# A decoder layer on eight cores: one attention loop over two chunks, and another order for what fills it

**Trace summary.** The page is one execution under the profiler, slowest core; times in us unless marked ns, Lnnn a source line. Parts: engine busy times, 40 slices in busy tenths (PEclk is TensorE's granted clock), DMA queues, the critical chain, the costliest instruction groups (busy, mean ns, idle before and its releaser), DMA issues.

```text
span 1972.5 us, 33058 instructions; the slowest of 8 cores (1958.6 to 1972.5 us)
## 1 busy us (share of the span) xinstructions
PE 1752.3 (89%) x10830; PEld 874.0 (44%) x10830; DVE 859.6 (44%) x1276; ACT 658.2 (33%) x1089; POOL 314.3 (16%) x253
## 2 busy tenths in 40 slices
PE   2786877778888894899999999989999999999999
PEld 0332333244455563455555555545444444444444
DVE  1555547657776651443334245334323233232230
ACT  2433442235455552343234225324303112121120
POOL 1433437543432410000001000000000000000000
PEclk9998989989899965899999999999999999999999
DMA  8444877844745607357456446535556665566553
GB/s 181 139 136 92 156 120 151 212 120 105 179 105 127 156 18 222 126 188 220 131 196 203 151 145 202 165 111 174 179 179 199 192 215 179 169 212 190 174 153 119
DMA packets 173875, 315.11 MB, mean 160 GB/s; under 512 B 35200, under 2 KB 79360, under 8 KB 170576
## 3 DMA queue, kind: packets, MB, share of 16 engines
q1 hardware_dynamic: 170288, 289.39, 48.0%
q0 software_dynamic: 2256, 23.25, 8.6%
q10 hardware_dynamic: 1168, 0.36, 0.1%
HBM read 291.04 MB, written 64.01 MB: 180 GB/s over the span
## 4 chain that ended last, share of the span: by engine, by line
PE 77%; DVE 7%; DMA 6%; issue 4%; SPq 3%; ACT 2%; POOL 1%; DVEq 0%; ACTq 0%; POOLq 0%
PE ps L805 23%; PE ps L814 23%; PE ps L710 9%; PE ps L751 7%; PE ps L790 6%; PE ps L775 3%; DMA arena<-fd 2%; DVE arena L928 2%; DVE arena L1013 2%; PE ps L779 2%; PE ps L781 2%; DMA poolw<-pool_w 1%; DMA arena<-xT 1%; SPq L1178 1%; PE ps L695 1%
## 5 line engine op out<-in xcount | busy, mean ns | idle before, releaser
L814 PE MATMUL ps<-arena 128*128 128x512 bf16 x2048 | 463.9, 380 | 0.0
L805 PE MATMUL ps<-arena 128*128 128x512 bf16 x2048 | 458.5, 380 | 0.0
L710 PE MATMUL ps<-arena 128*128 128x512 bf16 x1312 | 334.8, 406 | 32.7 <-DVE arena L928 19.9
L1013 DVE TENSOR_TENSOR arena<-arena 128x512 bf16<-128x512 bf16 x384 | 222.2, 589 | 263.2 <-ACT arena L881 260.8
L881 ACT ACTIVATE arena<-ps 128x512 bf16<-128x512 f32 x384 | 225.2, 594 | 246.5 <-PE ps L751 242.5
L814 PEld LDWEIGHTS ps<-arena 128*128 128x128 bf16 x2048 | 195.1, 98 | 235.9 <-issue 7.0
L805 PEld LDWEIGHTS ps<-arena 128*128 128x128 bf16 x2048 | 193.8, 98 | 233.0 <-issue 6.1
L1039 DVE TENSOR_TENSOR arena<-arena 128x512 bf16<-128x512 f32 x256 | 178.0, 695 | 270.9 <-ACT arena L912 270.9
L912 ACT ACTIVATE arena<-ps 128x512 f32<-128x512 f32 x256 | 152.9, 597 | 358.4 <-PE ps L805 355.9
L710 PEld LDWEIGHTS ps<-arena 128*128 128x128 bf16 x1312 | 129.8, 103 | 210.2 <-issue 90.5
L751 PE MATMUL ps<-arena 64*128 64x128 bf16 x1536 | 196.2, 255 | 20.9 <-DMA arena<-qsc 11.4
(11 more groups left out here) (66 smaller groups left out, 1092.5 us busy)
## 6 DMA issues: line engine op xcount, KB each, us to landing
arena<-wup_bf SPq DMA_DIRECT2D x256, 256.0 KB, 3.2
arena<-wdn_bf SPq DMA_DIRECT2D x256, 256.0 KB, 2.8
arena<-xT SPq DMA_DIRECT2D x48, 512.0 KB, 5.7
arena<-wo_bf SPq DMA_DIRECT2D x64, 256.0 KB, 3.3
arena<-xT SPq DMA_DIRECT2D x8, 2048.0 KB, 9.3
out<-arena SPq DMA_DIRECT2D x64, 256.0 KB, 2.1
arena<-vsc SPq DMA_DIRECT2D x72, 192.0 KB, 5.2
arena<-vsc SPq DMA_DIRECT2D x16, 768.0 KB, 9.7
```

Of the source, the lines that this page charges most:

```text
L710: t = e.matmul(bank(k["bank"]), lhsT=lhsT, rhs=rhs, start=kt == 0, stop=kt == 7)
L805: t = e.matmul(bank(k["bank"]), lhsT=wring[k["wt"] % NW][:, j, :], rhs=cT[:, j, :], start=j == 0, stop=j == 7)
L814: t = e.matmul(bank(k["bank"]), lhsT=wring[k["wt"] % NW][:, j, :], rhs=ffT[:, 8 * q + j, :], start=q + j == 0, stop=q == 3 and j == 7)
L1013: e.tensor_tensor(out=PT[i % 3].rearrange("p (a b) -> p a b", a=2), in0=PTr[i % 3].rearrange("p (a b) -> p a b", a=2), in1=bass.AP(tab.ten ...
```

**Starting point.**

| | before |
|---|---|
| time, median of 3 | 1976.59 us (lowest 1976.15) |
| the profiled execution, its own time | 1974.09 us |
| its span (slowest core, 5) | 1972.5 us |
| spans of the 8 cores | 1958.6 to 1972.5 us |
| busy PE, DVE, ACT, POOL | 1752.3, 859.6, 658.2, 314.3 us |
| share of PE in the chain that ended last | 77% |

**Reference program.**

```python
def reference(x, ...):
    a = rms_norm(x, mix_norm_g)
    proj = a @ w_in                        # 1024 -> u | q | k | v, 512 each
    y_pool = multiscale_pool_mixer(u)      # trailing means over 2/4/8/16 tokens, minus the token,
                                           # then a 128x128 map per group and a scale
    y_attn = dilated_attention_mixer(q, k, v)   # 8 heads, patterns (128,1), (512,4), (2048,16),
                                           # combined by their softmax denominators
    h = x + concat([y_pool, y_attn]) @ w_out
    c = rms_norm(h, mlp_norm_g)
    return h + square(relu(c @ w_up)) @ w_down  # 1024 -> 4096 -> 1024
```

**Change tried.** The two calls of `attention` become one over 384 units, and every piece of fill carries the number of the unit ahead of which it goes. Blocks 10 and 11 are projected without their pooled part u (order q, k, v); their eight u groups follow, four at units 174 to 182 and four at 193 to 205. From unit 182 on the loads of the second chunk may be asked for; at 189 SyncE waits for the projections so far and asks for the first 14 weight tiles and the residual; at 213 it waits for all of the projection phase and asks for the mixed tile; MLP items go in from 215 to 386. In memory the weight ring moves to the space of the q, k and v weights, cT over that of the u weights, and the first hT buffer ends below aT, so that the early loads touch nothing that the u groups need.

```diff
--- before.py
+++ after.py
@@ -215,12 +215,15 @@
 
 
 OWN_ORDER = "u0 q0 u1 u2 q1 u3 v0 q2 v1 q3 v2 k0 v3 k1 k2 k3".split()
+QKV_ORDER = "q0 k0 v0 q1 k1 v1 q2 k2 v2 q3 k3 v3".split()
+U_ORDER = "u0 u1 u2 u3".split()
 HALO_ORDER = "v0 k0 v1 k1 v2 k2 v3 k3".split()
 
 
-def block_thunks(P, pend, b, sq_next):
-
-    order = OWN_ORDER if b >= 4 else (["u0", "u1", "u2", "u3"] if b == 3 else []) + HALO_ORDER
+def block_thunks(P, pend, b, sq_next, order=None):
+
+    if order is None:
+        order = OWN_ORDER if b >= 4 else (["u0", "u1", "u2", "u3"] if b == 3 else []) + HALO_ORDER
     n = len(order)
     at = {}
 
@@ -243,6 +246,8 @@
         tick(pend)
         if i == n - 1:
             P.n["mm_end%d" % b] = P.total["mm"]
+    if order[0] == "u0" and b > 9:
+        at.clear()
     return [lambda i=i: thunk(i) for i in range(n)]
 
 
@@ -321,41 +326,31 @@
              "sq_q sq_k k_bones k_rs z_mul zst0 zst1 zst2 vst").split()
 
 
-def attention(P, c, loads, fill, lead, start, last, conv_at):
-
-    n = 8 * 24
-    base = (c - 1) * n
-    pend = []
-    filled = 0
-    joined = False
-
-    def fill_to(want):
-        nonlocal filled
-        while filled < want:
-            fill[filled]()
-            filled += 1
-
-    fill_to(lead)
+def attention(P, pend, loads, fill, conv_at):
+
+    n = 2 * 8 * 24
+    fill = list(fill)
     for idx in range(n + 2):
         if idx < n:
-            i = base + idx
+            i = idx
             H, s = i // 24, i % 24
             p, g, blocks = UNITS[s]
-            j, hh = (H % 8) // 2, H % 2
+            c, j, hh = 1 + H // 8, (H % 8) // 2, H % 2
             bank = 2 + i % 2
             use = P.bump("mb%d" % bank)
             P.bump("sc")
             P.bump("p_mul")
             P.add("S", c=c, i=i, H=H, s=s, p=p, blocks=blocks, j=j, hh=hh, bank=bank, use=use)
-        fill_to(min(last, lead + int((last - lead) * max(0, idx + 1 - start) / (n - start))))
+        while fill and fill[0][0] <= idx:
+            fill.pop(0)[1]()
         if idx in conv_at:
             convert(P)
         tick(pend)
         if idx >= 2:
-            i = base + idx - 2
+            i = idx - 2
             H, s = i // 24, i % 24
             p, g, blocks = UNITS[s]
-            j, hh = (H % 8) // 2, H % 2
+            c, j, hh = 1 + H // 8, (H % 8) // 2, H % 2
             P.bump("pv")
             P.add("PV", c=c, i=i, H=H, s=s, p=p, blocks=blocks, j=j, hh=hh)
             if s >= 8 and s % 4 == 3:
@@ -363,22 +358,23 @@
                 P.bump("o_cp")
                 P.add("ON", H=H, hh=hh, g=g, i=i, on=on, pair=H // 2)
                 if hh:
-                    def ex(H=H, g=g, on=on):
+                    def ex(H=H, j=j, c=c, g=g, on=on):
                         y = P.bump("o_ex")
                         P.bump("y_mul")
                         P.bump("yst%d" % (y % 2), 16)
-                        P.add("OY", pair=H // 2, j=(H % 8) // 2, c=c, g=g, y=y, on=on)
+                        P.add("OY", pair=H // 2, j=j, c=c, g=g, y=y, on=on)
                     pend.append([2, ex])
-            for ld in [x for x in loads if x[0] <= i + 1 and (x[2]["c"] <= c or filled == len(fill))]:
+            for ld in [x for x in loads if x[0] <= i + 1 and (x[2]["c"] == 1 or P.n.get("kv_end"))]:
                 loads.remove(ld)
                 emit_load(P, ld[1], ld[2])
-        if c == 1 and filled == len(fill) and not joined:
-            joined = True
-            P.join(PROJ_SEMS)
-            first_weights(P)
-    for _ in range(2):
+    while pend:
         tick(pend)
-    fill_to(len(fill))
+    assert not fill
+
+
+def spread(fill, start, end):
+
+    return [(start + int((end - start) * i / len(fill)), f) for i, f in enumerate(fill)]
 
 
 
@@ -497,15 +493,30 @@
         loads.remove(ld)
         emit_load(P, ld[1], ld[2])
     P.banks = [b for b in P.banks if b < 2]
-    fill = [t for b in range(8, 12) for t in block_thunks(P, pend, b, "pool")]
-    fill += [lambda: tick(pend) for _ in range(12)]
-    attention(P, 1, loads, fill, 16, 0, len(fill), tuple(range(10, 150, 14)))
-    load_mix(P, 0)
-    load_resid(P, 0)
-    fill = [lambda it=it: mlp_item(P, it) for it in ITEMS]
-    attention(P, 2, loads, fill[:ITEMS.index(("u", 3, 20, 0))], 0, 10, ITEMS.index(("u", 3, 20, 0)), ())
+    def kv_end():
+        P.n["kv_end"] = 1
+
+    def early():
+        P.add("EARLY", mm=P.total["mm"], x_on=P.total["x_on"], x_norm=P.total["x_norm"])
+        first_weights(P)
+        load_resid(P, 0)
+
+    def joined():
+        while pend:
+            tick(pend)
+        P.join(PROJ_SEMS)
+        load_mix(P, 0)
+
+    proj = [t for b in range(8, 12) for t in block_thunks(P, pend, b, "pool", QKV_ORDER if b > 9 else None)]
+    for t in proj[:16]:
+        t()
+    late = [t for b in (10, 11) for t in block_thunks(P, pend, b, "pool", U_ORDER)]
+    items = [lambda it=it: mlp_item(P, it) for it in ITEMS]
+    cut = ITEMS.index(("u", 3, 20, 0))
+    fill = spread(proj[16:], 0, 174) + spread(late[:4], 174, 182) + [(182, kv_end), (189, early)] + spread(late[4:], 193, 205) + [(213, joined)] + spread(items[:cut], 215, 386)
+    attention(P, pend, loads, fill, tuple(range(10, 150, 14)))
     P.banks += [2, 3]
-    for t in fill[ITEMS.index(("u", 3, 20, 0)):]:
+    for t in items[cut:]:
         t()
     return P
 
@@ -587,6 +598,7 @@
     xst = [A.take(4096, F32) for _ in range(4)]
     xsq = [A.take(2048) for _ in range(4)]
     rstd = A.take(2048, F32)
+    AT_START = A.at
     aT = [A.take(8192).rearrange("p (k t) -> p k t", k=8) for _ in range(2)]
     raw = [A.take(2048, F32) for _ in range(3)]
     sq = [A.take(1024) for _ in range(2)]
@@ -625,10 +637,12 @@
     jxF = T.take(512, F32)
 
     C = Carver()
+    cT = C.take(8192).rearrange("p (k t) -> p k t", k=8)
     wring = [C.take(2048).rearrange("p (k c) -> p k c", k=8) for _ in range(NW)]
-    cT = C.take(8192).rearrange("p (k t) -> p k t", k=8)
+    hT = [C.take(16384, F32).rearrange("p (m t) -> p m t", m=8)]
+    assert C.at <= AT_START
+    hT.append(C.take(16384, F32).rearrange("p (m t) -> p m t", m=8))
     ffT = C.take(32768).rearrange("p (f t) -> p f t", f=32)
-    hT = [C.take(16384, F32).rearrange("p (m t) -> p m t", m=8) for _ in range(2)]
     mixb = C.take(8192).rearrange("p (k t) -> p k t", k=8)
     rl = [C.take(2048, F32) for _ in range(2)]
     rstc = C.take(2048, F32)
@@ -1182,6 +1196,10 @@
                 ew.wait_ge(S["y_mul"], y + 1)
                 t0 = (c - 1) * CH + g * 512
                 e.dma_start(out=mixs[4 + j, :, t0:t0 + 512], in_=ys[y % 2]).then_inc(S["yst%d" % (y % 2)], 16)
+            elif kind == "EARLY":
+                ew.wait_ge(S["mm"], k["mm"])
+                ew.wait_ge(S["x_on"], k["x_on"])
+                ew.wait_ge(S["x_norm"], k["x_norm"])
             elif kind == "JOIN":
                 for n, v in k["totals"].items():
                     ew.wait_ge(S[n], v)
```

**Forecast.** PE work was taken to bound the kernel almost everywhere, except where the change acts, with about 32 us of waits on PE's path. Terms -25 +4 -9 = -30 us, from 1976.6 to about 1947, 8 in 10 between 1922 and 1966.

**Outcome.** Slower: a run takes 3.6% more time than it did.

| | before | after |
|---|---|---|
| time, median | 1977.07 us | 2048.29 us |
| ratio, 95% interval | | 1.0361 [1.0337, 1.0384] |
| the profiled execution's slowest core, its span | 1972.5 us | 2046.2 us (core 7) |
| mean granted clock of the eight cores | 0.943 to 0.949 | 0.912 to 0.920 |
| busy PE | 1752.3 us | 1812.5 us |

The change made the kernel 71 us slower (0.0361 x 1977), where 30 us less had been forecast. The medians are of all executions, and the ratios leave out the few in which one half of the chip was disturbed (here one of four of each kernel, 2209.68 and 2181.59 us).

A forecast was written before the change was run, and what follows sets the result against it.

The forecast's parts named there:

- 182 units at an estimated 1.70: First-chunk attention with thinner projection fill: 182 units at 1.70 us each, 310 us, against 1.9 us each before.
- The old stretch: Filled attention units before the change: 154 units from about 405 to 704 us, 1.9 us each.
- The 33 units behind it: Nearly bare units after unit 182, with four groups in them, probably at the low clock: 50 us.
- 25 us net: Between fill and MLP: earlier loads remove 32 us of waits, 7 us of mixed-tile wait remains; 25 us less.
- waits for queries, values and mixed tile: Second-chunk waits on PE's path, 11.4, 3.0 and 17.7 us: first two and most of the third go.
- MLP work moves up into attention: PE work of 13 further units, about 0.7 us each, leaves the full MLP phase: 9 us less.
- the thin fill at +4 us: First-chunk attention: same groups lying thinner, 360 us for 215 units against 356 for 202, 4 us more.
- The risk it named: Early loads delay second-chunk values, thin fill drops the clock before unit 182: near 1985 us, within 2%; no separate chance.

**Why the prediction was wrong.**

The forecast was 1947 us, 30 us faster; the change made it 2048.29 us, 71 us slower, outside the range of 1922 to 1966.

**The main cause.** Attention runs in units, and between them TensorE gets projection groups of eight matmuls as fill. Work that has to follow a group a little later is kept in a list with a count, and is handed out when the count has been lowered to nothing. Behind each projection group such steps are the sum of squares (for q and k) and the pooling windows and their 128x128 map (for the pooled part u). The diff deletes a line, `pend = []`, which gave the attention loop a list of its own, and passes the projection's list to the loop instead. From then on each attention unit lowers the counts of the projection's steps, which only projection groups did before. A count of 2 used to end with the next group, some 6 us on (3.2 units of 1.83 us); now it ends in the group's own unit. On TensorE the sum of squares then stands right behind its own group, and waits for its squares. In one example TensorE stood idle for 2.6 us while VectorE copied the group (0.69 us) and GpSimd squared it (1.34 us), and none of the matmuls further down the list started in that time. Put alone into the kernel before, the shared list took it from 1977.04 to 2045.02 us (ratio 1.0355), 70 us; with a list of its own put back in the changed kernel's attention loop, up to unit 174, the ratio to the kernel before fell from 1.0361 to 1.0092, 53 us. The two agree that it is the main cause, 53 to 70 us.

**How a few microseconds of wait become 70.** On the slowest core of each, a unit took 2.25 us in the kernel before with only the shared list, against 1.83. Core 1 of both, whose matmul records are all there, shows what the time is made of. From its first unit to 700 us, 135 units with the shared list have 58.9 us of idle and 242.9 us of busy time, and 159 units before have 41.9 and 248.7. So each unit takes 0.41 us more, of which 0.17 are idle time and 0.24 longer busy time, with the granted clock at 0.82 instead of 0.93. In the changed kernel 0.17 of each come on top on this core (59.6 and 238.8 us in 138 units), with the clock at 0.74 and less fill in each unit. In the timeline of the changed kernel the clock lies at either of two levels: stretches of 5 us between 450 and 560 us have 0.50 (465 to 470, 475 to 480, 490 to 495) or 1.00 (495 to 505, 510 to 515), and a sum of squares takes 376 or 585 ns. The Trainium skill's page "TensorE: Matmul & The Clock Gate", section "A second HAM failure mode: psum-queue depth-cycling", tells of another kernel in which short idle times between groups of matmuls made the clock swing between half and full speed. The trace agrees with such a swing: these two levels, and a mean of 0.73 from 400 to 700 us. That the waits bring the clock down is shown by the kernel before, where the shared list alone took it from 0.90 to 0.93 on the eight cores to 0.81 to 0.82; how a wait does it is not shown.

**The step that failed** is the term "182 units at an estimated 1.70" (310 us), for the stretch in which projection groups fill attention. It took the old time of a unit, made it smaller because each unit would carry less fill, and took the order of the later steps as given. Measured were 413.7 to about 811.7 us, 398 us or 2.19 us each: 88 us more than forecast. The prediction read the loop's new placement of groups and missed what the common list does to the steps behind them. (The old stretch was read as 405 to 704 us; its first score matmul stands at 414.7 and its 154th unit at about 694.7 us, 1.82 us each and not 1.9.) The 33 units behind it, forecast at 50 us and a wait of 7, took 72 us to the first MLP group at 884.0 us.

**What it had right.** It expected 25 us net from asking earlier for the second chunk's loads, the weights, the residual and the mixed tile, and that held. On TensorE's path the waits for queries, values and mixed tile (11.4, 3.0 and 17.7 us) became one of 4.7. As time: the kernel with one loop, early loads and the shared list, but the groups in their old order and as dense as before, had a ratio of 1.0213, and the kernel before with only the shared list 1.0355; the difference, 0.0142 or 28 us (give or take 6), is what the loads brought, together with whatever the single loop and the new memory layout do. These two ran on different chips, each against the kernel before. Right too, and more than forecast, was that MLP work moves up into attention. In the profiled executions, from the first MLP group to the end the slowest core took 1162.2 us instead of 1179.3, 17 us less where 9 had been forecast, and the part ahead of it, from the first attention unit on, took 470.3 us instead of 378.5.

**What it mis-sized.** It put the thin fill at +4 us, for 13 more units, with 9 us of MLP work off. The kernel before with 48 groups over 186 units instead of 154 was 24 us slower, at a clock of 0.84 instead of 0.93. And it had no term for the late pooled parts, the eight groups of u that now come at units 174 to 205: their maps wait 19.3 us for VectorE between 700 and 960 us, where TensorE had no such wait before. With attention's own list put back up to unit 174 they still wait 18.7 us (700 to 900 us); but from unit 174 on that kernel lowers the counts with every unit as well, so the late place and the short count are not told apart there. The terms do not add up: 70 (shared list) + 24 (thin fill) - 28 (loads) = 66, and with the maps' 19 us 85, against the 71 measured; without the list 24 - 28 = -4, with the maps 15, against the 18 that are left with attention's own list put back (ratio 1.0092). They were measured in different surroundings, and that the maps' 19 us are on the path in full was not tried apart.

**The risk it named** was that the early loads hold up the second chunk's values and that the thin fill drops the clock ahead of unit 182, for 1985 us. The first half did not come: TensorE does not wait on the values in the changed kernel, and the loss begins with the first units, far ahead of the first early load. The second half did: thin fill alone took the clock from 0.93 to 0.84 and cost 24 us. Even both together, as the prediction priced them, stay 63 us short of the measured time.

**Why the clock alone misleads.** The clock had fallen together with the rate, which looked like thin fill. But the changed kernel with its groups as dense as before (40 over 128 units instead of 174) gained 13 us of 71, and with half as many matmuls again in each group it lost 46 us more, with the clock at 0.76 instead of 0.73. The low clock was in part the effect of the waits.

**What to carry to other kernels.**

When steps are put off by a count, look at who lowers the count: a change that merges two loops or two lists can shorten every distance between producer and consumer without touching either. On an engine that works in order, compare the order of the instructions before and after, and see what stands right behind each producer. And when the clock falls together with the rate, look for many short waits before blaming a lack of work; here, adding work for the engine cost 46 us and mended nothing.

**What the runs showed of the hardware.**

Core 1 of each kernel, between 400 and 700 us: with TensorE idle for 46.6 us the mean clock was 0.92 before; with 48.3 us idle and 48 groups of fill over 186 units instead of 154 it was 0.84; with 49.0 us in the changed kernel with attention's own list put back 0.86; with 58.5 us with the shared list alone 0.82; with 68.3 us with the shared list, one loop and the early loads 0.81; and with 60.3 us in the changed kernel 0.74. Over the eight cores the clocks of a kernel lie close together, as 0.90 to 0.93 before, 0.84 to 0.86 with that thin fill, 0.81 to 0.82 with the shared list alone and 0.71 to 0.75 in the changed kernel. So idle time alone does not give the clock: the kernel with the most of it is not the one with the lowest clock.

VectorE's multiplication by the bias table took 566 ns on average in the same 300 us of the changed kernel's slowest core against 767 before, with GpSimd less often busy beside it (80.3 against 117.5 us): a step can be quicker in a slower kernel. Whether GpSimd is the reason was not tried.
